# Expert gate and up matrices loaded as one run of eight rows a partition, token rows stored in the matching order

**Profile.** How to read it: one execution, slowest core, us unless ns; L and a number is a source line. 1 busy time by engine, 2 the same in 40 slices (tenths; PEclk the granted TensorE clock), 3 DMA queues, 4 the chain that set the end, 5 groups by cost and what they waited for, 6 DMA issues and landing times. The chain is left out here.

```text
span 1712.3 us, 20946 instructions
## 1 busy us (share of the span) xinstructions
PE 1372.7 (80%) x7966; PEld 755.2 (44%) x7966; DVE 458.3 (27%) x994; ACT 343.0 (20%) x732; POOL 305.2 (18%) x403
## 2 busy tenths in 40 slices
PE   5999989939977777777739998686799877777771
PEld 3544555625544444444424444453455444444440
DVE  1066444241100100100034987224111000100004
ACT  3144323121100000000022544442111000000002
POOL 1110010111211111111106757000121111111110
PEclk9999868869999999999969999788899999999996
DMA  7810110489999999999983005003999999999994
GB/s 206 259 51 1 19 31 13 53 342 418 419 420 420 420 421 420 420 421 420 403 303 141 0 0 203 15 13 156 379 419 419 421 421 421 419 420 419 421 409 187
DMA packets 99154, 477.80 MB, mean 279 GB/s; under 512 B 25586, under 2 KB 28690, under 8 KB 49912
## 3 DMA queue, kind: packets, MB, share of 16 engines
q1 hardware_dynamic: 86040, 452.41, 65.5%
q0 software_dynamic: 13056, 24.62, 5.3%
HBM read 467.24 MB, written 28.27 MB: 289 GB/s over the span
## 5 line engine op out<-in xcount | busy, mean ns | idle before, releaser
L1618 PE MATMUL psum<-ring,arena 128*64 128x256 f32 x4096 | 472.0, 385 | 94.2 <-DMA ring<-in_w_expert_up 56.2
L1618 PEld LDWEIGHTS psum<-ring,arena 128*64 128x64 f32 x4096 | 293.9, 138 | 254.7 <-DMA ring<-in_w_expert_up 78.0
L1639 PE MATMUL psum<-ring,arena 128*64 128x512 f32 x1024 | 242.3, 615 | 77.4 <-issue 75.7
L1742 POOL COPY arena<-arena 128x1 int32 (+1 forms) x122 | 23.2, 190 | 841.3 <-DVE arena L1720 645.5
L1639 PEld LDWEIGHTS psum<-ring,arena 128*64 128x64 f32 x1024 | 80.5, 140 | 194.6 <-issue 190.9
L1720 DVE COPY arena<-psum 128x512 f32<-128x512 f32 x64 | 44.3, 691 | 329.7 <-PE psum L1639 329.7
L2183 PE MATMUL psum<-arena,ring 128*128 128x512 f32 x256 | 113.2, 601 | 1.5 <-PEq L121 1.5
L1711 DVE TENSOR_TENSOR arena<-psum,arena 128x256 f32<-128x256 f32 x64 | 27.2, 424 | 304.3 <-ACT arena L1683 304.3
L2426 DVE SCALAR_TENSOR_TENSOR psum<-arena,psum 128x512 f32<-128x512 f32 x136 | 102.8, 756 | 14.4 <-PE psum L2197 9.8
L1677 ACT ACTIVATE arena<-psum 128x512 f32<-128x512 f32 x64 | 38.2, 597 | 322.1 <-PE psum L1605 322.1
L2144 POOL TENSOR_TENSOR ring<-ring 128x512 f32<-128x512 f32 x72 | 91.6, 1273 | 37.9 <-ACT ring L2324 24.3
(11 more groups left out here) (408 smaller groups left out, 1242.9 us busy)
## 6 DMA issues: line engine op xcount, KB each, us to landing
ring<-in_w_expert_gate SPq DMA_DIRECT2D x64, 2048.0 KB, 34.3
ring<-in_w_expert_up SPq DMA_DIRECT2D x64, 2048.0 KB, 34.5
ring<-in_w_expert_down SPq DMA_DIRECT2D x64, 2048.0 KB, 34.5
ring<-in_w_pw SPq DMA_DIRECT2D x4, 2048.0 KB, 25.1
ring<-y_rows SPq DMA_DIRECT2D x16, 512.0 KB, 6.9
ring<-in_w_in_mix SPq DMA_DIRECT2D x3, 2048.0 KB, 42.3
ring<-in_w_out_mix SPq DMA_DIRECT2D x1, 4096.0 KB, 18.7
ring<-in_w_pw SPq DMA_DIRECT2D x1, 4096.0 KB, 12.8
```

The source lines that it names most:

```text
L1618: last = nc.tensor.matmul(P[q * CAP:(q + 1) * CAP, bank, 0:HF], Q["xt"][:, c, h, :], w[:, h, c, q * HF:(q + 1) * HF], start=(h == 0 and c ...
L1639: last = nc.tensor.matmul(P[q * CAP:(q + 1) * CAP, 4, :], Q["hidt"][:, c, h, :], ring(u)[2][:, h, c, q * HB:(q + 1) * HB], start=(h == 0 a ...
```

**Old kernel.**

| | us |
|---|---|
| median of 3 runs (1716.49 to 1721.05) | 1719.28 |
| span of the profiled execution | 1712.3 |
| PE (matmul) busy | 1372.7 |
| DVE busy | 458.3 |
| ACT busy | 343.0 |
| POOL busy | 305.2 |

**Task.**

```
def rmsnorm(x, g):
    y = xf * lax.rsqrt(jnp.mean(xf * xf, axis=-1, keepdims=True) + EPS)
    return (y * g)
...
    x = x + hier_moe(rmsnorm(x, norm_ffn[layer]), ...)
...
    def expert_block(args):              # xblk: rows of tokens, 1024 features
        xblk, e = args
        hid = jax.nn.silu(xblk @ w_eg[e]) * (xblk @ w_eu[e])   # w_eg, w_eu: 1024 x 512
        return hid @ w_ed[e]                                   # w_ed: 512 x 1024
```

**Patch.** For gate and up, partition p now takes rows 8p to 8p+7 of the matrix, one run of 16384 bytes in DRAM, where it took rows 4p to 4p+3 and 512+4p to 512+4p+3, two runs of 8192 bytes. The place of the data in the ring (half h, column block c) and the down matrix's load are unchanged. So that the gathered half rows fit, the scaling writes the token rows in another order of features: the first half of a stored row holds features 8p to 8p+3 of all p, the second half features 8p+4 to 8p+7. It does so in two instructions a tile, which read groups of four elements with a gap of four.

```diff
@@ scale, per tile of tokens
-                nc.vector.scalar_tensor_tensor(out=self.HN[t][0:r, :], in0=X[0:r, t, :], scalar=SM[0:r, 32 + t:33 + t], in1=FG[0:r, :],
-                                               op0=ALU.mult, op1=ALU.mult).then_inc(f_h_ready, 1)
+                for h in range(2):
+                    mine = lambda v: v.rearrange("n (p h c) -> n h p c", h=2, c=4)[:, h]
+                    last = nc.vector.scalar_tensor_tensor(out=self.HN[t][0:r, h * HB:(h + 1) * HB].rearrange("n (p c) -> n p c", c=4), in0=mine(X[0:r, t, :]),
+                                                          scalar=SM[0:r, 32 + t:33 + t], in1=mine(FG[0:r, :]), op0=ALU.mult, op1=ALU.mult)
+                last.then_inc(f_h_ready, 1)
@@ load_weights
-                src = src.rearrange("(h p c) f -> p h c f", h=2, p=128)
+                src = src.rearrange("(p h c) f -> p h c f" if i < 2 else "(h p c) f -> p h c f", h=2, p=128)
                 sp.dma_start(dst, src).then_inc(loaded[f"{n}{u}"], 16)
```

**Outcome.** The edit hardly moved the run time (-0.48%).

The changed kernel takes 1708.47 us (median of 5 runs, 1706.84 to 1714.03); the kernel before, run beside it on the same chip, 1719.28 us (median of 5, 1713.42 to 1721.05). The ratio is 0.9952, 95% interval 0.9934 to 0.9970: by it 8.3 us less, between 5 and 11 (the two medians lie 10.8 us apart). The profiled execution of the changed kernel took 1714.03 us, the slowest of its five, and its span is 1712.3 us, by chance the same as that of the profile before. The gain therefore has to be looked for in stretches of the trace, not in the span.

The account below looks back on a forecast made before the run. The prediction took the kernel to be bound by DMA byte rate where the change acts. Fewer runs save 5 to 9 us, scaling adds under 1 us: minus 6 us in sum, forecast 1713.5 us, range 1706 to 1722.

Parts of the forecast that it names:

- the byte rate alone sets the pace of the stages: Expert stages: DMA engines full at 420 GB/s, TensorE busy only 30.93 of 40 us, so TensorE's waits do not count.
- The size: Gate and up loads: half the runs save 0.04 to 0.07 us a matrix, 5 to 9 us over 128 matrices.
- its two rates: Weight loads: 415 GB/s in runs of 4096 bytes, 428 (422 later) in runs of 8192, giving the fixed cost.
- the sum: Whole kernel: 5 to 9 us saved on loads against under 1 us of added scaling, together minus 6 us.
- The row that the size was taken from: Stretches with almost only weights in flight: second pointwise matrix at 415 GB/s, prefetched expert matrices at 428.
- The scaling in two instructions: VectorE's scaling of token rows: 0.1 to 0.3 us added to 1284 ns, under 1 us in all.
- The counter-case: Gathers, scatters wait behind longer runs, scaling doubles: layers start some 3 us later, no rate gain, 1725 us; slower by >0.3%: 0.12.

**Why the prediction was right, and where its evidence was weak.**

The main cause is the number of runs. A run is a stretch that is contiguous in DRAM and in the ring. Every run of a weight load costs its DMA engine some 8 to 10 ns beside its bytes, and the DMA engines are full through nearly all of both expert stages. With half the runs for gate and up, the rate in full stretches went from 417 to 421 GB/s up to 421 to 426 GB/s, the two stages became 9.2 us shorter, and the kernel 8.3 us faster (5 to 11). When the long runs were cut in two in the ring while each partition took the same 16 KB of DRAM, the rate fell back to 418 to 422 GB/s and the time to 1715.1 us, 22 of the 128 gate and up matrices having kept their long run; with gate and up in runs of 4096 bytes the kernel took 1736.5 us at 410 to 413 GB/s. Where in a transfer these nanoseconds arise no run shows.

- That the byte rate alone sets the pace of the stages was right. In their middle TensorE is busy for 30 to 34 of 40 us before and after. In a 40 us stretch near the start of each stage it is busy throughout, but the DMA engines are full there too, and the rate rose from 417 to 423 and from 418 to 421 GB/s. In four further kernels the rate followed the runs per engine, from 411 GB/s with the most to 426 with the fewest. So did the time, except that the kernel with the fewest, down in long runs too, took 1706.6 us and cannot be told by it from the 1706.9 us of the changed kernel with its loads in flight bounded.
- The size was put at 5 to 9 us from 5 to 9 ns a run (its two rates give 5 to 10 ns), and the sum at minus 6 us. By the ratio 8.3 us and 8.1 ns were measured for the change, 9.1 ns when the runs were halved, and 9 to 10 ns by the rates, so the term belonged at its upper end. The forecast of 1713.5 us took its middle; the median was 1708.5 us, inside the range of 1706 to 1722.
- The row that the size was taken from was weaker than the argument made it. It set a load in runs of 4096 bytes (415 GB/s) against 8 us of prefetched matrices at 428 GB/s. Counted from the first load of that burst, the same 8 us read 418 GB/s in the changed kernel, in which they should have been faster, and 427 when the window is moved by 0.1 us. A rate of 418 would have made the fixed cost some 2 ns. That the estimate came out near the truth is in part luck; the 40 us stretches show the cost, at 417 to 421 against 421 to 426 GB/s.
- The scaling in two instructions was to add 0.1 to 0.3 us a tile and under 1 us in all. It takes 1.42 us in place of 1.284 us, 0.14 us more.
- The counter-case, gathers and scatters of token rows waiting behind longer runs, is visible and costs next to nothing. From issue to landing the gathers went from a median of 6.8 to 8.7 us and the scatters from 6.8 to 8.0 us. In the expert loop a gather is issued three experts ahead, and TensorE was held up only by the first of a layer; in the second layer that one took 8.16 us in place of 7.67 us.
- The prediction said nothing of the queue of loads, and there the chain of waits changed its face: the loads were under way for 42 us in place of 34. It is no part of the gain: with at most six matrices in flight and landings after 31.2 us the kernel took 1706.9 us.

The Trainium skill, "DMA: Bandwidth & Descriptors", section "Why small descriptors are slow (HBM only)", names a fixed overhead of about 3 cycles per packet and 32 bytes of descriptor metadata per operation. At the 850 MHz and 435 GB/s of its section "Where 436 GB/s comes from", an estimate by that page of the Trainium skill, with a run as one packet, is 3.5 + 1.2 = 4.7 ns a run, and 4.8 us for this change. The traces agree in kind; in size they show 8 to 10 ns, and that decides. The 427 GB/s of the kernel with the fewest runs lies under that section's fabric ceiling of 435 GB/s, but above the some 358 GB/s that it names as the binding limit between HBM and SBUF; here too the measurement decides.

**What to carry to other kernels.**

Where the DMA engines are full for most of a kernel, count the runs per engine and not the bytes alone. Some 9 ns for each were worth 1% of the rate when two thirds of the weights went from runs of 8 KB to 16 KB, and by an estimate from the same cost the next doubling is worth half as much. A layout in which each partition takes consecutive rows of a matrix gives the longest run, and the other operand can be put in the same order of features where it is written anyway, here for 0.14 us a tile. Read such a rate from stretches of tens of microseconds, and compare the length of the stage rather than the span of one execution, whose other parts moved by 4 to 5 us here.

**What the runs showed of the hardware.**

- A run is what is contiguous on both sides. A stretch of 16 KB in DRAM, written to two places of a partition, went as two packets (96338 packets against 82770), and the rate was that of two runs (418 to 422 GB/s, against 417 to 421 before).
- The time of a load from issue to landing says little of the rate: it was 34.3 us at 417 to 421 GB/s before, 42.6 us at 421 to 426 with the long runs, and 31.2 us at 423 to 426 with the long runs once the number of loads in flight was bounded.
- Reads in groups of four elements with a gap of four cost VectorE nothing that shows: 748 ns for 512 elements a partition, where another instruction of that kind and shape, without gaps, takes 745 to 756 ns. Half of the 1284 ns for 1024 elements in one piece is 642 ns, so the price is that of the second instruction, and of two in a row a part overlaps (1.42 us together).
